# Splitting each attention exp and each attention mask into two instructions, one for each head group

### Which function is being tuned?

```python
h = RMSNorm(x); z = h @ w_in       # -> q (8x64), k (2x64), v (2x64), g_a, u, g_p (512 each)
q, k = rms(q), rms(k)              # per head
s = einsum('bqkgd,bskd->bkgqs', q, k) * 64 ** -0.5
s = where((rel >= 0) & (rel <= 128), s, NEG_INF)      # rel = q_pos - k_pos
p = softmax(concat([s, sink]))[..., :-1]
o = einsum('bkgqs,bskd->bqkgd', p, v)
y = x + concat([o * silu(g_a), pool(u) * silu(g_p)]) @ w_out
```

### What was edited?

The exp of a unit becomes two instructions of 512 columns, and so does the mask. The first mask waits for the first exp only. TensorE still waits for both exps before it writes `BS` again, and for both masks before it reads `PT`.

```diff
@@ TensorE, scores
                     if n > 1:
-                        pe.wait_ge(s_ex, n - 1)
+                        pe.wait_ge(s_ex, 2 * (n - 1))
@@ TensorE, weighted values
-                    pe.wait_ge(s_mk, n)
+                    pe.wait_ge(s_mk, 2 * n)
@@ ScalarE
                     act.wait_ge(s_sc, n)
                     if n > 2:
                         act.wait_ge(s_pv, n - 2)
-                    h.activation(out=PT[(n - 1) % 2][:].rearrange("p h q -> p (h q)"), in_=BS[:], func=AF.Exp,
-                                 scale=0.125).then_inc(s_ex, 1)
+                    for hh in range(2):
+                        h.activation(out=PT[(n - 1) % 2][:, hh], in_=BS[:, hh * 512:(hh + 1) * 512], func=AF.Exp,
+                                     scale=0.125).then_inc(s_ex, 1)
@@ VectorE
-                    pt = PT[(n - 1) % 2][:].rearrange("p h (c q) -> p (h c) q", c=4)
                     m = mask_c if u % 2 == 1 else mask_f if n == 1 else mask_p
                     dve.wait_ge(s_cst2, 16)
-                    dve.wait_ge(s_ex, n)
-                    h.tensor_tensor(out=pt, in0=pt, in1=m.unsqueeze(1).to_broadcast([128, 8, 128]),
-                                    op=ALU.mult).then_inc(s_mk, 1)
+                    for hh in range(2):
+                        pt = PT[(n - 1) % 2][:, hh].rearrange("p (c q) -> p c q", c=4)
+                        dve.wait_ge(s_ex, 2 * n - 1 + hh)
+                        h.tensor_tensor(out=pt, in0=pt, in1=m.unsqueeze(1).to_broadcast([128, 4, 128]),
+                                        op=ALU.mult).then_inc(s_mk, 1)
```

### What did one profiled run look like?

One profiled execution on the slowest core, in us unless ns is written; L12 is line 12 of the kernel. 1 busy time (PEld: TensorE's weight loads), 2 busy tenths in 40 slices (PEclk: granted clock), 3 DMA queues, 4 the chain that ended last, 5 costly groups with the idle time before them and its releaser, 6 DMA issues.

```text
span 300.8 us, 5047 instructions; the slowest of 8 cores (292.5 to 300.8 us)
## 1 busy us (share of the span) xinstructions
PE 261.5 (87%) x1623; PEld 121.3 (40%) x1623; DVE 156.5 (52%) x234; ACT 161.9 (54%) x278; POOL 86.6 (29%) x84
## 2 busy tenths in 40 slices
PE   4149896875798998399999999999999999999994
PEld 1136332332543474145454534434353444433341
DVE  1291211299656672031797996320647754167842
ACT  4253676777278876027776745124585744365410
POOL 0700000175768456000031467000053643002320
PEclk9999998997799999699999999799999999999999
DMA  5999994032608999794033023002303043045765
GB/s 157 277 161 171 157 221 173 11 112 97 212 0 103 179 272 180 152 181 43 8 136 137 9 76 127 20 2 78 139 2 139 17 158 130 0 125 199 237 223 197
DMA packets 15338, 37.76 MB, mean 125 GB/s; under 512 B 5952, under 2 KB 6496, under 8 KB 15265
## 3 DMA queue, kind: packets, MB, share of 16 engines
q1 hardware_dynamic: 7631, 28.09, 29.8%
q0 software_dynamic: 7104, 8.00, 19.1%
q10 hardware_dynamic: 578, 1.35, 1.5%
HBM read 36.76 MB, written 11.21 MB: 159 GB/s over the span
## 4 chain that ended last, share of the span: by engine, by line
PE 74%; issue 7%; ACT 7%; DMA 5%; DVE 5%; DVEq 1%; ACTq 0%; SPq 0%
PE B L660 37%; PE B L729 17%; DMA xb<-xh 4%; PE B L655 3%; PE BDEN L708 3%; PE BS L692 3%; PE B L620 2%; PE BPV L712 2%; PE B L670 2%; DMA xr<-xh 2%; ACT hn L826 2%; PE B L682 1%; DVE hT L940 1%; PE B L641 1%; DVE PT L1002 1%
## 5 line engine op out<-in xcount | busy, mean ns | idle before, releaser
L660 PE MATMUL B<-hT,win 128*128 128x512 bf16 (+1 forms) x552 | 133.1, 391 | 7.3 <-issue 6.0
L660 PEld LDWEIGHTS B<-hT,win 128*128 128x128 bf16 x552 | 53.7, 100 | 72.4 <-issue 18.7
L729 PE MATMUL B<-wout,mixT 128*128 128x512 bf16 x256 | 60.6, 379 | 0.0
L1122 POOL TENSOR_TENSOR mixT<-rden,sga 128x512 bf16<-128x512 f32 x16 | 23.5, 1467 | 128.8 <-DVE rden L1016 125.8
L1002 DVE TENSOR_TENSOR PT<-PT,cstf 128x1024 bf16<-128x1024 bf16 x32 | 27.7, 864 | 29.9 <-ACT PT L897 29.7
L897 ACT ACTIVATE PT<-BS 128x1024 bf16<-128x1024 f32 x32 | 32.6, 1020 | 16.1 <-PE BS L692 13.3
L1111 POOL TENSOR_TENSOR pta<-uT 128x527 f32<-128x527 f32 x16 | 21.2, 1326 | 61.3 <-ACT uT L860 44.0
L729 PEld LDWEIGHTS B<-wout,mixT 128*128 128x128 bf16 x256 | 23.5, 98 | 28.5 <-issue 3.6
L1025 DVE TENSOR_TENSOR ysb<-B,xr 128x512 f32<-128x512 f32 (+1 forms) x34 | 23.2, 686 | 18.4 <-PE B L729 15.0
L933 DVE SCALAR_TENSOR_TENSOR hn<-xb,st,nwb_s 128x1024 bf16<-128x1024 f32 x16 | 21.5, 1343 | 7.7 <-ACT st L832 6.9
L993 DVE SCALAR_TENSOR_TENSOR mixT<-B,cstf,sgp 128x512 bf16<-128x512 f32 x16 | 11.7, 745 | 23.8 <-PE B L682 23.8
(11 more groups left out here) (116 smaller groups left out, 273.7 us busy)
## 6 DMA issues: line engine op xcount, KB each, us to landing
xr<-xh SPq DMA_DIRECT2D x16, 512.0 KB, 4.4
y<-ysb SPq DMA_DIRECT2D x16, 512.0 KB, 2.9
xb<-xh SPq DMA_DIRECT2D x14, 512.0 KB, 6.0
win<-w_in POOLq DMA_DIRECT2D x9, 512.0 KB, 18.9
wout<-w_out POOLq DMA_DIRECT2D x8, 256.0 KB, 10.9
xb<-xh ACTq DMA_DIRECT2D x2, 512.0 KB, 11.1
nks<-ck SPq DMA_DIRECT2D x1, 1016.0 KB, 18.8
nvs<-cv SPq DMA_DIRECT2D x1, 1016.0 KB, 21.3
```

Of the source, the lines that this page charges most:

```text
L660: ins = h.matmul(bank[:, 0:T], win[:, j, k, :], H[:, k, 0:T], start=(k == 0), stop=(k == 7))
L729: ins = h.matmul(bank[0:rows, :], mx[:, m, b * 128:b * 128 + rows], wout[:, m, nh * 512:(nh + 1) * 512], start=(m == 0), stop=(m == 7))
L1122: h.tensor_tensor(out=mixT[t % 2][:, 0:4, b * 128:(b + 1) * 128], in0=rden[:].rearrange("p (c q) -> p c q", c=4), in1=sga[:, :, b * 128:(b ...
```

### How fast was the old version?

| what | before |
|---|---|
| time, median of 2 runs | 300.79 us (300.65 to 300.92) |
| profiled execution, its own time | 302.38 us |
| its span, slowest core (core 1) | 300.8 us |
| spans of the 8 cores | 292.5 to 300.8 us |
| PE busy | 261.5 us (87%) |
| ACT busy | 161.9 us (54%) |
| DVE busy | 156.5 us (52%) |
| POOL busy | 86.6 us (29%) |
| granted TensorE clock, mean of core 1 | 0.964 |
| chain that ended last | PE 74%, issue 7%, ACT 7%, DMA 5%, DVE 5% |

### Did it help?

Run time went up by 1.3%.

| | before | with the change |
|---|---|---|
| median time | 302.02 us (300.0 to 305.36, 10 runs) | 305.88 us (304.22 to 307.08 in ten of 11 runs) |
| ratio | | 1.0129, 95% interval 1.0088 to 1.0171 |
| profiled execution, its own time | 302.38 us | 308.12 us |
| its spans, slowest core; all eight | 300.8; 292.5 to 300.8 us | 306.5; 295.9 to 306.5 us |
| DVE busy, slowest core | 156.5 us | 165.7 us |

One of the 11 runs, at 335.43 us, had one die disturbed and is not in the ratio. The change makes the kernel 1.3% slower, about 3.9 us. The mean of the eight spans went from 295.8 to 299.9 us in the profiled executions, so it is not one core alone that lost. Rows of the kernel before are from its slowest core, core 1, and rows of the changed kernel from its own, core 6, unless said otherwise.

A forecast was written before the change was run, and what follows sets the result against it. TensorE was taken as the bound in later tiles, waiting only in the first tile's attention. There +0.7 (exps), +0.6 (masks) and -0.6 us (latency) gave +0.7, part vanishing in slack: 301.3 us, range 299.6 to 303.2.

The forecast's parts named there:

- The masks' price: VectorE, split masks: 0.15 us more per pair, 4.8 us in all; 1.2 us in the first tile's 8 units.
- Counting half of it: First tile's attention: of VectorE's added 1.2 us only half, 0.6 us, was put on the path.
- The later tiles cost nothing: Later tiles' attention, three quarters of the change: TensorE busy all 22.00 us of 208 to 230 us, so only slack is used.
- The exps: ScalarE, split exps: 174 ns more per unit, 5.6 us in all; first tile 1.4 us, half counted, 0.7.
- The shorter latency of a unit: First tile: exp and mask end after 1.7 us in place of 1.9, giving back 0.2 us about three times, 0.6.

The follow-up runs named there:

- the two-input additions: Kernel before, masks and exps whole, plus after each mask an unused VectorE addition of 16 columns with both inputs in SBUF; ratio 1.0047 (1.0009 to 1.0086).

### Why was the prediction wrong?

The main cause: each mask multiplies two operands that both lie in SBUF, and VectorE is held in such an instruction while a GpSimd addition that started before it still runs. A whole mask was held once; two halves are held twice. It costs where VectorE's queue is full and TensorE waits for it, in the attention of the first tile. Two mask pairs there took 1.89 and 2.49 us in place of 0.95 and 1.56. With these two of the 32 masks made whole again and all else split, the ratio fell from 1.0129 (1.0088 to 1.0171) to 1.0046 (1.0010 to 1.0082); with only the exps split it was 1.0020 (0.9991 to 1.0048).

The prediction was 301.3 us, 0.5 above the 300.79 known then, with a range up to 303.2. Measured were 305.88 us beside 302.02. Of the 4.6 us between forecast and measurement, 1.2 belong to the kernel before, which took 302.02 us in ten runs and not the 300.79 of the first two; the other 3.4 are the change's, +3.9 us in place of +0.5. The direction was right, the size was not: one term of the sum was far too small.

- **The masks' price: this is the step that failed.** The prediction took 0.15 us more for a pair of masks, an estimate with no row behind it, 1.2 us for the first tile's eight, and counted half of it, 0.6. The trace has 38.3 us for 64 halves against 27.7 for 32 whole, 0.33 us more a unit. In the first tile the masks' busy time went from 6.90 to 9.56 us. The fixed price was even smaller than assumed: where nothing holds them, two halves back to back take 0.75 us against 0.68. The rest is the hold. The trace before had the sign of it: a mean of 864 ns for identical masks whose median was 693 and whose longest took 1567. The prediction took that mean as a price by width, though identical instructions of such different lengths must be waiting inside.
- **Counting half of it.** VectorE was busy for 14.79 of 15 us between 60 and 75 us, in the kernel before. Where an engine hardly idles and the next stage waits for it, half is too little: the two pairs added 1.87 us to VectorE, and the copy of VectorE that the next tile waits for came 2.0 us later. The next tile's first matmuls came 1.6 us later on average over the cores, 2.0 in the pair of cores read side by side.
- **The later tiles cost nothing, it said, because TensorE is busy for all 22.00 us of a window.** Not quite: with the first tile's masks whole and all others split the ratio was 1.0041 (1.0009 to 1.0073), about 1.2 us, part of which may be the exps'. In the second tile's attention TensorE waits 1.4 us in place of 0.4 for a VectorE product, and the window 208 to 230 us has 21.67 us busy. A full row in one window told nothing of a VectorE that falls a further microsecond behind.
- **The exps.** The prediction took twice the 597 ns of a 512-column activation, 174 ns more a unit and 5.6 us in all, and put 0.7 us on the path. One half does take 594 ns, but two back to back overlap: a pair takes 1.08 us against 1.02 for the whole, and ScalarE's time on the exps rose by 2.0 us. The sum of two durations was not the price of two instructions. With only the exps split the next tile started at 76.7 us, as before, so none of it is seen there.
- **The shorter latency of a unit**, 0.2 us, was to give back 0.6. It came where VectorE was free: in the first two units exp and mask end 1.61 us after the exp's start, where it was 1.82. It gave nothing back in units 5 to 8, where TensorE waits: there a mask does not start when its exp ends, but when VectorE has worked off what stands ahead of it, and the same stretch grew in all four, in unit 5 from 4.6 to 5.5 us.
- **The clock was left out.** TensorE stood idle for 3.5 us in place of 2.3 ahead of the next tile (means of the eight cores). The granted clock in 75 to 92 us was 0.81 on average in place of 0.85, which is some 0.6 us of these 17 as an estimate. More of it may lie behind: a further stretch at half clock, beginning at 112.4 to 116.4 us, stands in 18 of the 32 cores of the four kernels whose next tile came 1.6 us late or more (the change, masks only, the two-input additions, the two masks alone), and in 2 of the 32 of the four whose next tile came on time (before, exps only, the first tile's masks whole, the two masks whole). That the delay brings this stretch is read from the traces, not isolated by a run, and what it costs was not measured.

The Trainium skill, in "SBUF — State Buffer", section "Who interferes with whom", says that a VectorE instruction with two SBUF inputs contends with a GpSimd instruction that reads SBUF. The Trainium skill, in the same page's section "SBUF: two separate sides", adds that the one that starts first holds the shared ports for its whole length. By that rule an instruction of any size waits for the end of the addition; the trace agrees, as an extra addition of 16 columns took 1.03 us beside GpSimd's work, while a reduction of 16 columns with one input took 0.16 in the same place.

What stays open: how much of the first tile's delay reaches the slowest core. With only the two held masks of the first tile split, the next tile was 1.7 us late, yet the slowest core's ratio was 0.9972 (0.9931 to 1.0014). Much of that is in which runs it counts: it leaves out the five highest of twelve, and over all twelve the median is 305.03 us against 303.97 for the kernel before, and the mean of the eight spans is up 1.6 us. With all masks and exps split but those two masks, the mean was up 1.0 us. The two together give 2.6 us, and the full change has some 2 to 3, so the parts add up on the mean of the cores; on the slowest core a cost of the two masks alone is not shown. Nor was it tried to let the split masks run with GpSimd's additions taken away.

### What carries over to other kernels?

Before splitting an instruction, look at the spread of its durations and not only at the mean: if identical instructions take 0.69 to 1.57 us, something holds them, and each piece can be held for as long as the whole. On a chip as measured here, a VectorE instruction with two SBUF operands beside GpSimd additions of about 1 us should be one large instruction rather than two; an operand in PSUM or a form with one input was not held. And put what is added to an engine that is busy for 14.8 of 15 us fully on the path.

### What did the runs show of the hardware that was not expected?

- Durations of back-to-back instructions overlap in the profile. Two exps of 594 ns take 1.08 us, two masks of about 415 ns take 0.75 us; what a split costs is read from the pair, not from twice one duration.
- The hold does not shrink with the instruction. Additions of 16 columns took 1.02 to 1.03 us in the first tile and up to 1.24 us elsewhere, half masks up to 1.49 us, whole ones up to 1.57 us in the kernel before.
- GpSimd gains a part of what VectorE loses: the addition that met a mask took 1.32 us, and 1.06 when it started just ahead of the second half. GpSimd's busy time fell from 86.6 to 84.0 us.
- TensorE shows a gap near 120 us, for which no wait on another engine is recorded, in four to seven of the eight cores of every kernel, the one before too. Gaps of over 1 us stand in 46 of the 72 cores of the nine traces and last up to 8.7 us. The timeline of the kernel before (core 1) has this one:

```profile
125.55 1.46 PE L660 MATMUL B<-hT,win 128*128 128x512 bf16 x3 [5.98 <-issue]
```

Wherever all 1623 matmuls are recorded it stands at the same one, and in all 46 cores it ends 1.0 to 1.6 us after a 16 KB transfer of the profile's "instruction" kind on DMA queue q8 has ended: at 123.99 us here, and at 129.05 ahead of the 130.46 at which the 6.4 us gap of the changed kernel ends. So TensorE appears to wait there for its next instructions; no run moved the one to see the other move. The gap falls on other cores in each execution, and in eight of the nine traces the slowest core is the one with the longest gap. That makes the slowest core's time a blunt measure of a change of this size, and is a likely reason why the mean of the eight spans parted kernels that the slowest core's time did not.
